# Doubling inverse of a chunked WKV scan: N and Q side by side, their products fused

**Trace summary.** How to read it: one execution, slowest core, us unless ns; L and a number is a source line. 1 busy time by engine, 2 the same in 40 slices (tenths; PEclk the granted TensorE clock), 3 DMA queues, 4 the chain that set the end, 5 groups by cost and what they waited for, 6 DMA issues and landing times.

```text
span 8044.0 us, 94548 instructions; the slowest of 8 cores (7947.7 to 8044.0 us)
## 1 busy us (share of the span) xinstructions
PE 5411.9 (67%) x32160; PEld 3810.7 (47%) x32160; DVE 2507.7 (31%) x4035; ACT 2187.9 (27%) x4095; POOL 904.1 (11%) x643
## 2 busy tenths in 40 slices
PE   9466565756566666666666666666666667999984
PEld 9345444544445454545454545454545453444432
DVE  0333333333333334342424242424342432110002
ACT  0233333232323233333333333333333331110000
POOL 0011011010110101010101010101010001222201
PEclk9978686868686767777777777777777777989876
DMA  5210010101010101010101010101010006767633
GB/s 180 55 12 9 6 12 2 13 2 13 2 12 2 13 2 12 2 13 2 13 2 12 2 12 2 12 2 13 2 12 2 2 2 64 73 65 73 63 119 101
DMA packets 448952, 202.52 MB, mean 25 GB/s; under 512 B 426736, under 2 KB 437872, under 8 KB 442096
## 3 DMA queue, kind: packets, MB, share of 16 engines
q0 software_dynamic: 413952, 112.77, 14.3%
q1 hardware_dynamic: 34544, 83.69, 3.1%
HBM read 296.60 MB, written 12.58 MB: 38 GB/s over the span
## 4 chain that ended last, share of the span: by engine, by line
PE 65%; issue 11%; DVE 11%; ACT 9%; DMA 2%; POOL 2%; DVEq 0%; ACTq 0%; POOLq 0%; SPq 0%
PE pb L425 19%; PE pb L682 11%; PE pb L675 11%; PE pb L679 8%; PE pb L364 3%; ACT big L652 2%; PE pb L926 2%; PE pb L650 1%; DVE big L781 1%; DVE big L574 1%; DVE big L687 1%; DVE big L667 1%; PE pb L730 1%; ACT big L676 1%; PE pb L651 1%
## 5 line engine op out<-in xcount | busy, mean ns | idle before, releaser
L425 PE MATMUL pb<-big 128*128 128x512 bf16 (+1 forms) x6272 | 1530.1, 409 | 90.2 <-DMA big<-w_in 82.2
L675 PE MATMUL pb<-big 128*128 128x128 f32 x6144 | 962.8, 307 | 191.6 <-DVE big L667 190.7
L425 PEld LDWEIGHTS pb<-big 128*128 128x128 bf16 (+1 forms) x6272 | 647.6, 104 | 921.8 <-issue 517.3
L682 PE MATMUL pb<-big 128*128 128x128 f32 x6144 | 949.0, 303 | 159.3 <-ACT big L676 127.0
L684 DVE TENSOR_TENSOR big<-pb,big 128x512 f32<-128x512 f32 x640 | 442.8, 692 | 1908.7 <-PE pb L682 1908.7
L675 PEld LDWEIGHTS pb<-big 128*128 128x128 f32 x6144 | 871.9, 219 | 226.1 <-issue 215.5
L682 PEld LDWEIGHTS pb<-big 128*128 128x128 f32 x6144 | 836.0, 211 | 254.7 <-issue 223.9
L676 ACT COPY big<-pb 128x512 f32<-128x512 f32 x768 | 449.8, 586 | 1787.9 <-PE pb L675 1786.5
L679 PE MATMUL pb<-big 128*128 128x128 f32 x5120 | 780.7, 303 | 0.0
L679 PEld LDWEIGHTS pb<-big 128*128 128x128 f32 x5120 | 727.7, 219 | 0.0
L636 PE MATMUL pb<-big 128*128 128x128 bf16 x512 | 64.8, 307 | 781.0 <-DVE big L626 647.2
(11 more groups left out here) (192 smaller groups left out, 5574.1 us busy)
## 6 DMA issues: line engine op xcount, KB each, us to landing
big<-w_in POOLq DMA_DIRECT2D x160, 512.0 KB, 13.3
big<-ada_w SPq DMA_DIRECT2D x16, 2048.0 KB, 7.8
big<-ada_w SPq DMA_DIRECT2D x16, 1024.0 KB, 4.9
big<-x SPq DMA_DIRECT2D x8, 1024.0 KB, 4.9
big<-w_out_a POOLq DMA_DIRECT2D x16, 512.0 KB, 10.7
big<-w_out_b POOLq DMA_DIRECT2D x16, 512.0 KB, 13.4
big<-w_o POOLq DMA_DIRECT2D x4, 2048.0 KB, 15.6
big<-x SPq DMA_DIRECT2D x32, 256.0 KB, 3.0
```

Source lines behind the costliest of these rows:

```text
L425: P.pe(lambda kc=kc: nc.tensor.matmul(bank[0:np_out, :], lhsT=slot[:, kc, wc0:wc0 + M], rhs=rhs_fn(kc), start=(kc == 0), stop=(kc == KC - 1)),
L675: P.pe(lambda bX=bX, i=i, cur=cur: nc.tensor.matmul(bX[:, i * 128:(i + 1) * 128], lhsT=R_(Qq[cur][:, i, :]), rhs=R_(Pq[cur][:, i, :]), sta ...
L682: P.pe(lambda bZ=bZ, i=i, nxt=nxt: nc.tensor.matmul(bZ[:, i * 128:(i + 1) * 128], lhsT=R_(Pq[nxt][:, i, :]), rhs=R_(Nn[:, i, :]), start=Tr ...
```

**Old kernel.**

| what | value |
|---|---|
| time, median of 2 runs | 8000.74 us (7983.41 to 8018.07) |
| profiled execution, its time | 8045.53 us |
| profiled execution, span of its slowest core | 8044.0 us |
| TensorE (PE) matmul busy | 5411.9 us, 67% |
| TensorE weight load (PEld) busy | 3810.7 us, 47% |
| VectorE (DVE) busy | 2507.7 us, 31% |
| ScalarE (ACT) busy | 2187.9 us, 27% |
| share of PE in the chain that ended last | 65%; L682 11%, L675 11%, L679 8% |
| mean granted clock of TensorE, that core | 0.774 |

**Task.**

```python
def step(S, inp):
    r_t, w_t, k_t, v_t, a_t, b_t = inp
    sa = jnp.einsum('dbhij,dbhj->dbhi', S, a_t)
    S = S * w_t[..., None, :] + sa[..., :, None] * b_t[..., None, :] + v_t[..., :, None] * k_t[..., None, :]
    y = jnp.einsum('dbhij,dbhj->dbhi', S, r_t)
    return S, y
```

**Modification.** N and Q lie side by side in one buffer, NQ, with P as before, all doubled. Level 0 squares Q and P. Each of the following four levels multiplies N and Q by P in one product of 256 columns, then squares P; VectorE adds N and copies Q out of two banks, ScalarE copies P. Two last groups and a final product end the batch. The mask cm of the cumulative sum is held in BF16 and loaded once through the other DMA queue.

```diff
@@ -475,8 +475,7 @@
             KT = sb("KT", [128, 8, 128], BF16, s1)
             BT = sb("BT", [128, 8, 128], BF16, s1)
             Pq = [sb("Pq%d" % i, [128, 4, 128], F32, s1) for i in range(2)]
-            Qq = [sb("Qq%d" % i, [128, 4, 128], F32, s1) for i in range(2)]
-            Nn = sb("Nn", [128, 4, 128], F32, s1)
+            NQ = [sb("NQ%d" % i, [128, 4, 2, 128], F32, s1) for i in range(2)]
             H32d = sb("H32d", [128, 128], F32, s1)
             Hbd = sb("Hbd", [128, 128], BF16, s1)
             VTz = sb("VTz", [128, 2, 8, 128], BF16, s1)
@@ -663,29 +662,44 @@
                         for i, c in enumerate(cs):
                             P.pe(lambda c=c, i=i, r0=r0: nc.tensor.matmul(pb[5][:, i * 128:(i + 1) * 128], lhsT=btl[r0:r0 + 64, c * 128:(c + 1) * 128], rhs=rat[r0:r0 + 64, c, 128:256], start=True, stop=True),
                                  reads=['rat_a', 'btl'], writes=['pb5'])
-                        P.dve(lambda d=d: V.tensor_tensor(out=Pq[0][:].rearrange("p i f -> p (i f)"), in0=pb[4][:], in1=maskP[:, d, :], op=ALU.mult), reads=['pb4', 'maskP'], writes=[('Pq', 0)])
-                        P.dve(lambda d=d: V.tensor_tensor(out=Qq[0][:].rearrange("p i f -> p (i f)"), in0=pb[5][:], in1=maskP[:, 1 - d, :], op=ALU.mult), reads=['pb5', 'maskP'], writes=[('Qq', 0)])
-                        P.pool(lambda: G.tensor_tensor(out=Nn[:], in0=Qq[0][:], in1=ident_f[:].unsqueeze(1).to_broadcast([128, 4, 128]), op=ALU.add), reads=[('Qq', 0), 'ident_f'], writes=['Nn'])
-                        for lev in range(1, 7):
-                            cur = (lev - 1) % 2
-                            nxt = lev % 2
-                            bX, bY, bZ = pb[lev % 2], pb[2 + lev % 2], pb[4 + lev % 2]
-                            kX, kY, kZ = 'pb%d' % (lev % 2), 'pb%d' % (2 + lev % 2), 'pb%d' % (4 + lev % 2)
+                        i0 = insts[0]
+                        fl = lambda t: t.rearrange("p i f -> p (i f)")
+                        v3 = lambda bk_: bk_[:].rearrange("p (i f) -> p i f", f=128)
+                        P.dve(lambda d=d: V.tensor_tensor(out=fl(Pq[0][:]), in0=pb[4][:], in1=maskP[:, d, :], op=ALU.mult), reads=['pb4', 'maskP'], writes=[('Pq', 0)])
+                        P.dve(lambda d=d: V.tensor_tensor(out=NQ[0][:, :, 1, :], in0=v3(pb[5]), in1=maskP[:, 1 - d, :].rearrange("p (i f) -> p i f", f=128), op=ALU.mult), reads=['pb5', 'maskP'], writes=[('NQq', 0)])
+                        P.pool(lambda: G.tensor_tensor(out=NQ[1][:, :, 0, :], in0=NQ[0][:, :, 1, :], in1=ident_f[:].unsqueeze(1).to_broadcast([128, 4, 128]), op=ALU.add), reads=[('NQq', 0), 'ident_f'], writes=[('NQn', 1)])
+                        for i in range(4):
+                            P.pe(lambda i=i: nc.tensor.matmul(pb[0][:, i * 128:(i + 1) * 128], lhsT=Pq[0][:, i, :], rhs=NQ[0][:, i, 1, :], start=True, stop=True), reads=[('Pq', 0), ('NQq', 0)], writes=['pb0'])
+                        P.act(lambda: A.copy(out=NQ[1][:, :, 1, :], in_=v3(pb[0])), reads=['pb0'], writes=[('NQq', 1)])
+                        for i in range(4):
+                            P.pe(lambda i=i: nc.tensor.matmul(pb[4][:, i * 128:(i + 1) * 128], lhsT=NQ[0][:, i, 1, :], rhs=Pq[0][:, i, :], start=True, stop=True), reads=[('Pq', 0), ('NQq', 0)], writes=['pb4'])
+                        P.act(lambda: A.copy(out=fl(Pq[1][:]), in_=pb[4][:]), reads=['pb4'], writes=[('Pq', 1)])
+                        for k in range(1, 5):
+                            cur = k % 2
+                            nxt = 1 - cur
+                            A_ = [pb[2 * (k % 2)], pb[2 * (k % 2) + 1]]
+                            kA = ['pb%d' % (2 * (k % 2)), 'pb%d' % (2 * (k % 2) + 1)]
+                            B_, kB = pb[4 + k % 2], 'pb%d' % (4 + k % 2)
                             for i in range(4):
-                                P.pe(lambda bX=bX, i=i, cur=cur: nc.tensor.matmul(bX[:, i * 128:(i + 1) * 128], lhsT=R_(Qq[cur][:, i, :]), rhs=R_(Pq[cur][:, i, :]), start=True, stop=True), reads=[('Qq', cur), ('Pq', cur)], writes=[kX])
-                            P.act(lambda bX=bX, nxt=nxt: A.copy(out=Pq[nxt][:].rearrange("p i f -> p (i f)"), in_=bX[:]), reads=[kX], writes=[('Pq', nxt)])
-                            if lev < 6:
-                                for i in range(4):
-                                    P.pe(lambda bY=bY, i=i, cur=cur: nc.tensor.matmul(bY[:, i * 128:(i + 1) * 128], lhsT=R_(Pq[cur][:, i, :]), rhs=R_(Qq[cur][:, i, :]), start=True, stop=True), reads=[('Qq', cur), ('Pq', cur)], writes=[kY])
-                                P.act(lambda bY=bY, nxt=nxt: A.copy(out=Qq[nxt][:].rearrange("p i f -> p (i f)"), in_=bY[:]), reads=[kY], writes=[('Qq', nxt)])
+                                P.pe(lambda i=i, cur=cur, A_=A_: nc.tensor.matmul(A_[i // 2][:, (i % 2) * 256:(i % 2 + 1) * 256], lhsT=Pq[cur][:, i, :], rhs=NQ[cur][:, i, :, :].rearrange("p a f -> p (a f)"), start=True, stop=True),
+                                     reads=[('Pq', cur), ('NQn', cur), ('NQq', cur)], writes=[kA[i // 2]])
                             for i in range(4):
-                                P.pe(lambda bZ=bZ, i=i, nxt=nxt: nc.tensor.matmul(bZ[:, i * 128:(i + 1) * 128], lhsT=R_(Pq[nxt][:, i, :]), rhs=R_(Nn[:, i, :]), start=True, stop=True), reads=[('Pq', nxt), 'Nn'], writes=[kZ])
-                            if lev < 6:
-                                P.dve(lambda bZ=bZ: V.tensor_tensor(out=Nn[:], in0=bZ[:].rearrange("p (i f) -> p i f", f=128), in1=Nn[:], op=ALU.add), reads=[kZ, 'Nn'], writes=['Nn'])
-                            else:
-                                i0 = insts[0]
-                                P.dve(lambda bZ=bZ, i0=i0: V.tensor_tensor(out=ATall[:, i0:i0 + 4, 384:512], in0=bZ[:].rearrange("p (i f) -> p i f", f=128), in1=Nn[:], op=ALU.add),
-                                      reads=[kZ, 'Nn'], writes=[('ATq', i_) for i_ in insts])
+                                P.pe(lambda i=i, cur=cur, B_=B_: nc.tensor.matmul(B_[:, i * 128:(i + 1) * 128], lhsT=NQ[cur][:, i, 1, :], rhs=Pq[cur][:, i, :], start=True, stop=True), reads=[('Pq', cur), ('NQq', cur)], writes=[kB])
+                            for h in range(2):
+                                Av = A_[h][:].rearrange("p (i a f) -> p i a f", i=2, a=2)
+                                P.dve(lambda h=h, Av=Av, cur=cur, nxt=nxt: V.tensor_tensor(out=NQ[nxt][:, 2 * h:2 * h + 2, 0, :], in0=Av[:, :, 0, :], in1=NQ[cur][:, 2 * h:2 * h + 2, 0, :], op=ALU.add), reads=[kA[h], ('NQn', cur)], writes=[('NQn', nxt)])
+                                P.dve(lambda h=h, Av=Av, nxt=nxt: V.tensor_copy(out=NQ[nxt][:, 2 * h:2 * h + 2, 1, :], in_=Av[:, :, 1, :]), reads=[kA[h]], writes=[('NQq', nxt)])
+                            P.act(lambda B_=B_, nxt=nxt: A.copy(out=fl(Pq[nxt][:]), in_=B_[:]), reads=[kB], writes=[('Pq', nxt)])
+                        for i in range(4):
+                            P.pe(lambda i=i: nc.tensor.matmul(pb[2][:, i * 128:(i + 1) * 128], lhsT=Pq[1][:, i, :], rhs=NQ[1][:, i, 0, :], start=True, stop=True), reads=[('Pq', 1), ('NQn', 1)], writes=['pb2'])
+                        for i in range(4):
+                            P.pe(lambda i=i: nc.tensor.matmul(pb[5][:, i * 128:(i + 1) * 128], lhsT=NQ[1][:, i, 1, :], rhs=Pq[1][:, i, :], start=True, stop=True), reads=[('Pq', 1), ('NQq', 1)], writes=['pb5'])
+                        P.dve(lambda: V.tensor_tensor(out=NQ[0][:, :, 0, :], in0=v3(pb[2]), in1=NQ[1][:, :, 0, :], op=ALU.add), reads=['pb2', ('NQn', 1)], writes=[('NQn', 0)])
+                        P.act(lambda: A.copy(out=fl(Pq[0][:]), in_=pb[5][:]), reads=['pb5'], writes=[('Pq', 0)])
+                        for i in range(4):
+                            P.pe(lambda i=i: nc.tensor.matmul(pb[0][:, i * 128:(i + 1) * 128], lhsT=Pq[0][:, i, :], rhs=NQ[0][:, i, 0, :], start=True, stop=True), reads=[('Pq', 0), ('NQn', 0)], writes=['pb0'])
+                        P.dve(lambda i0=i0: V.tensor_tensor(out=ATall[:, i0:i0 + 4, 384:512], in0=v3(pb[0]), in1=NQ[0][:, :, 0, :], op=ALU.add),
+                              reads=['pb0', ('NQn', 0)], writes=[('ATq', i_) for i_ in insts])
                     if p == 0 and d == 0:
                         dbg_dump("ATall", ATall[:], [('AT', i_) for i_ in range(16)] + [('ATq', i_) for i_ in range(16)])
                     P.cut(8)
```

More of the change, by code:

```diff
@@ L465, in build_program @@
             maskP = sb("maskP", [128, 2, 512], BF16, s1)
-            cm = sb("cm", [128, T], F32, s1)
+            cm = sb("cm", [128, T], BF16, s1)
             fr = sb("f_r", [128, T], F32, s1)
@@ L494, in build_program @@
             P.dma('pool', lambda: nc.gpsimd.dma_start(out=maskP[:], in_=maskP_d.rearrange("d p f -> p d f")), writes=['maskP'], key='c_mP')
-            P.dma('sp', lambda: nc.sync.dma_start(out=cm[:], in_=cm_d), writes=['cm'], key='c_cm')
+            P.dma('pool', lambda: nc.gpsimd.dma_start(out=cm[:], in_=cm_d), writes=['cm'], key='c_cm')
```

**Outcome.** Slower: a run takes 6.4% more time than it did.

| | kernel before | changed kernel |
|---|---|---|
| time, median | 7950.44 us (7908.63 to 8018.07, 10 runs) | 8488.25 us (8429.86 to 8754.58, 11 runs) |
| ratio, 95% interval | | 1.0642 (1.0586 to 1.0697) |
| profiled span, slowest core | 8044.0 us | 8425.6 us |
| PE matmul busy | 5411.9 us | 5225.2 us |
| PE weight load busy | 3810.7 us | 3578.0 us |

The change made the kernel 6.4% slower.

A forecast was written before the change was run, and what follows sets the result against it. TensorE, working in order, was taken as the limit in the doubling inverse; six waits (7.2 us) less 3.15 us gave +4.0 us a batch, times 128 +510 us, so 8490 us, range 8270 to 8750 us.

The forecast's parts named there:

- The sum: Doubling inverse: six waits, 7.2 us, less 3.15 us of old waits and gaps, +4.0 us a batch, +510 us over 128.
- old waits and gaps: Idle time in the old inverse that goes: 1.3 us at the last level and about 5 x 0.37 us, together 3.15 us.
- The level: Each inverse level: three groups of 0.89 us plus a 1.2 us wait, about 3.8 us against 3.04 us.
- The fusion saves little: Fused groups: half the weight loads of two groups go, but loads run under matmuls and as many columns stream.
- the rival forecast of about 7830 us: Fused 256-column product little dearer than narrow: -1.3 us a batch with 0.9 us waits; faster by over 2% had chance 0.05.
- VectorE fits under the groups: Inverse levels: VectorE's four halves of 0.35 us each fit under TensorE's groups.
- The clock held: TensorE busy about 70% of a level was expected to keep full clock; lost all through, near 10000 us.
- The later rise at a batch's start: Batch start, already at half clock: the rise to full clock would perhaps come later; no size given.

**Why the prediction was right.**

The main cause: in the changed kernel each level ends with the group that squares P, and the next level starts with P as its weights, so TensorE stands idle for 0.98 us while ScalarE copies P out of PSUM (a copy of 0.59 us, with 0.15 us before it and 0.25 us behind it). This happens six times in a batch instead of once: 768 waits, 717.9 us in all, against 159.3 us of idle time ahead of N's product before. The kernel before, with only the squares of P and Q swapped so that P comes last, and no fusion, took 1.0686 times its time; the change took 1.0642 times. The changed kernel with the fused products of the four middle levels multiplied by the batch's first P, so that they wait for no copy (N is then another matrix; width and work stay), came back to 7988.12 us, against 7910.66 us for the kernel before.

- **The sum.** The forecast took six waits of 1.2 us, less 3.15 us of old waits and gaps, as +4.0 us a batch and +510 us in all. Measured, from a batch's first squaring product to the end of its last product for N: the mean went from 20.4 us to 24.3 us, +3.9 us, and the blocks of inverses from 2993 us to 3503 us, +510 us. The forecast time was 8490 us, the median 8488.25 us. That this is closer than 2 us is luck: 8000.74 us, the time known then, and 510 us make 8511 us, and no step is given for the 20 us less; ten runs later put the kernel before at 7950.44 us; and the executions of the changed kernel from which the ratio is taken reach from 8430 to 8512 us. The +510 us is what was forecast well.
- **The level.** Three groups of 0.89 us and a wait of 1.2 us were to make some 3.8 us (3.87 us if added up), measured 3.84 us: beyond the streaming the wait costs 3.84 - 3 x 0.89 = 1.17 us. Its price was read where the old kernel already paid it, at its last level, where no group stood between P's square and its use.
- **The fusion saves little.** The forecast held that the weight loads run under the matmuls, so that halving them would do next to nothing for the time. With every fused product done as two narrow ones, the level took 3.90 us instead of 3.84 us. The Trainium skill, "TensorE: Matmul & The Clock Gate", section "Step-by-step: what each phase is for", says that TensorE pulls weight loads ahead of matmuls in flight when they go to the background weight buffer. By that rule a load has no price of its own here, and the rows agree: 16 narrow records with 16 loads took 1.86 us, 8 wide ones with 8 loads 1.80 us. So the rival forecast of about 7830 us fell: it needed a wide product that costs little more than a narrow one, and the wide group took 1.80 us, as much as two narrow groups of 0.89 us.
- **VectorE fits under the groups.** The forecast had four halves of 0.35 us in a level. A half's record lasts 0.42 us, and two follow each other 0.34 us apart; in the level shown all four had ended 0.7 us before P's copy did, so this size had no effect. It shows only once P's wait is away: then VectorE's last half holds the fused group back by 0.2 to 0.3 us.
- **The clock held.** It was feared that idle time in each level might lose the full clock. It did not, as these windows of one batch of the kernel before, and then of three batches of the changed kernel, show (from:to, us, busy us and instructions of PE, PEld, DVE, ACT, POOL, then PEclk, DMA share, GB/s):

```profile
3028.00:3052.00 24.00, 20.07 (x145) 19.03 (x145) 5.44 (x8) 6.44 (x11) 1.27 (x1) 0.86 0.00 1
```

```profile
3027.00:3054.00 27.00, 18.89 (x113) 16.82 (x113) 8.81 (x20) 4.10 (x7) 1.38 (x2) 0.94 0.00 1
3054.00:3081.00 27.00, 18.84 (x115) 16.64 (x116) 8.72 (x20) 4.10 (x7) 1.56 (x2) 0.94 0.00 1
3081.00:3109.00 28.00, 20.02 (x114) 17.30 (x114) 8.72 (x20) 4.10 (x7) 1.17 (x2) 0.88 0.00 1
```

  The granted clock is no lower than before, with TensorE idle nearly a third of the time; over all 32 blocks its mean went from 0.86 to 0.89, and a batch spent 4.9 us on average at half clock, against 5.1 us before. The later rise at a batch's start, named as a possibility, happens in some batches: the one that starts near 3081 us falls to half clock (1.2 GHz) behind its first group and streams its first fused group there:

```profile
3081.61 1.86 PE L675 MATMUL pb<-big 128*128 128x128 f32 x8
3084.29 3.75 PE L684 MATMUL pb<-big 128*128 128x256 f32 x8 [0.82 <-ACT big L676]
3087.83 1.38 PE L687 MATMUL pb<-big 128*128 128x128 f32 x8
```

- **The mask in BF16** had no effect that shows: the cumulative sum that reads it took 2.292 us each time, with FP32 and with BF16, and swapping two groups in the kernel before, with the mask as it was, made the whole loss.

What was not tried: keeping the fused product and hiding P's copy, for instance with P's square first and the copies of Q ahead of the adds of N. How long TensorE would then wait for VectorE's halves is not known; what the width itself could give is, by the rows above, 0.06 us a level.

**What to carry to other kernels.**

When a chain of small products alternates with copies out of PSUM, first write down for each group which copy it waits for, and put independent work between the two, if possible as long as the copy's round trip (1.17 us here beyond the streaming; a single group of 0.89 us leaves small gaps, and the level takes 3.0 to 3.1 us instead of 2.67 us). Fusing two groups into a wider one takes away such a filler, and here it gave only 0.06 us a level in return, because the wide product streamed for as long as two narrow ones and the weight loads ran under the matmuls. The price of an exposed wait could be read in the old kernel, at the one place where it was already exposed; it is worth looking for such a place.

**What the runs showed of the hardware that was not expected.**

- An FP32 product streamed in proportion to its columns in the two widths tried: 1.80 us for eight records of 256 columns, 1.86 us for sixteen of 128 columns.
- Levels with 0.98 us of idle time in every 3.84 us kept the full clock, whereas the pause between two batches, where the waits add up (0.82, 0.94 and 1.49 us with short groups between), was followed by two groups mostly or wholly at half clock (1.66 and 1.91 us for groups that else show 1.06 us).
- Which of a batch's groups is the first at full clock varies between neighbouring batches of one trace. In the changed kernel 80 of the 128 batches of the profiled core spent 3 to 4 us at half clock and took 23.8 us on average, and 47 spent 7 to 9 us there and took 25.3 us.
